# Last quad's gate and up products with the weights as stationary operand, small parts in thirds, no products of ones in the routing

### What is the reference?

```python
for layer in range(DEPTH):
    hn = rmsnorm(h, norm_mix[layer])
    mix = mixer_ab(hn, ...) if layer % 2 == 0 else mixer_cd(hn, ...)   # input products, recurrences, concat @ w_out
    h = h + mix
    h = h + hier_moe(rmsnorm(h, norm_ffn[layer]), ...)
return rmsnorm(h, norm_final)

def hier_moe(xf, ...):            # xf: 256 x 1024
    # top-1 group of 4, top-2 experts of its 8, weights combine[token, expert]
    for e in range(32):
        hid = jax.nn.silu(xf @ w_gate[e]) * (xf @ w_up[e])       # w_gate, w_up: 1024 x 256
        y = y + combine[:, e:e + 1] * (hid @ w_down[e])           # w_down: 256 x 1024
```

### Which lines change?

The last quad of each layer uses the weights as the stationary operand (128x128, strided by two) and the gathered tokens as the 32 moving columns, expert by expert, so its hidden values come out transposed; the transposes of the combine weights move between gate and up. The small parts of layer 0's output projection are made in thirds, and the head transposes stand after the first token block's products. The norms of layer input multiply by a diagonal matrix of the row factors. ScalarE's first norm waits for eight fills and not for all constants. The 16 products of ones in the routing go.

```diff
@@ -262,6 +262,7 @@
         bu_ps = pairs[2].rearrange("p b (h k c) -> p k h b c", h=2, k=2)
         gate_ps, up_ps = bank[2][:, 0:FF], bank[3][:, 0:FF]
         hidT_ps, q_ps = bank[2][:, 0:T], bank[3][:, 0:T]
+        q_last = bank[0][:, 0:T]
 
 
         loaded = [sem(f"loaded{s}") for s in range(SLOTS)]
@@ -803,7 +804,7 @@
                 sc.activation(s5[:, 6, :], s5[:, 1, :], ACT.Tanh, scale=0.5).then_inc(s5_act, 1)
 
 
-            act.wait_ge(consts, 1)
+            act.wait_ge(pool_step, 8)
             norm(0)
             for k, w in ((1, norm_ffn[0]), (2, norm_mix[1]), (3, norm_ffn[1])):
                 act.dma_start(NW[:, k, :], w.rearrange("(p c) -> p c", p=P)).then_inc(small_in, 16)
...
@@ -878,7 +879,10 @@
                         act.wait_ge(arg_ready, h + 1)
                         sc.activation(DEC[:, h], DEC[:, h], ACT.Exp).then_inc(decay_ready, 1)
 
-            for q in range(OUT0 + 1, OUT0 + 4):
+            split_hi(OUT0 + 1)
+            act.wait_ge(conv_ready, NH)
+            mix_hi(MT0, MT_hi, NH + 2, 2 * NH)
+            for q in range(OUT0 + 2, OUT0 + 5):
                 split_hi(q)
             for b in range(NB):
                 act.wait_ge(hT_psum, b + 1)
@@ -886,7 +890,7 @@
                               ACT.Copy).then_inc(mt_ready, 1)
             act.wait_ge(mt_ready, NB)
             mix_hi(MT0, MT_hi, 0, NH)
-            for q in range(OUT0 + 4, OUT1):
+            for q in range(OUT0 + 5, OUT1):
                 split_hi(q)
             norm(1)
             moe(0)
@@ -1008,7 +1012,7 @@
                         v.reciprocal(rinv[:, j:j + 1], rms[:, j:j + 1]).then_inc(rinv_ready, 1)
                         continue
                     d.then(v.reciprocal(rinv[:, j:j + 1], rms[:, j:j + 1]))
-                    v.tensor_scalar(XN[:, b, :], H[:, b, :], rinv[:, j:j + 1], None, ALU.mult).then_inc(xn_ready, 1)
+                    v.tensor_scalar(XN[:, b, 0:P], ident[:, :], rinv[:, j:j + 1], None, ALU.mult).then_inc(xn_ready, 1)
 
             def norm_columns(k):
                 if k == 0:
@@ -1377,6 +1381,15 @@
                     dve.wait_ge(*sems.count("q_psum", at))
                     v.tensor_copy(Q.rearrange("p b t -> p (b t)"), q_ps).then_inc(sems.of("q"), 1)
 
+                def last_hidden(at, wait_up):
+
+                    dve.wait_ge(*main.count("q_psum", at))
+                    for b in range(NB):
+                        v.tensor_copy(Q[:, b, :], q_last[:, b * P:(b + 1) * P]).then_inc(main.of(("ht", "q")[b]), 1)
+                    dve.wait_ge(*main.count("silu", at))
+                    wait_up()
+                    v.tensor_tensor(HT.rearrange("p c t -> p (c t)"), SG, up_ps, ALU.mult).then_inc(main.of("hid"), 1)
+
                 n0 = NQ * layer
                 onehot(0, main, 0)
                 choice_weights(layer)
@@ -1389,10 +1402,12 @@
                         further_lists(layer)
                         further_blocks(layer)
                     _, _, u_n, u_done = experts_of[layer][i][1][QE - 1]
-                    hidden(main, n0 + i, lambda: dve.wait_ge(u_done, u_n))
-                    if i + 1 < NQ:
+                    if i == NQ - 1:
+                        last_hidden(n0 + i, lambda: dve.wait_ge(u_done, u_n))
+                    else:
+                        hidden(main, n0 + i, lambda: dve.wait_ge(u_done, u_n))
                         gathered(main, n0 + i + 1)
-                    transposed(main, n0 + i)
+                        transposed(main, n0 + i)
                     if layer == 0 and i in preparation:
                         preparation[i]()
                 def add_experts(b, n):
@@ -1526,17 +1541,20 @@
                                                   scalar=PT[:, 48 + 4 * k + j:49 + 4 * k + j], in1=GC[:, j, :],
                                                   op0=ALU.mult, op1=ALU.add))
                 v.tensor_tensor(MT0[:, NH + j, :], GC[:, j, :], GB[:, j, :], ALU.mult).then_inc(conv_ready, 1)
-            split_lo(OUT0)
-            mix_part(1, MT0, MT_hi, MT0_lo, NH, 2 * NH)
+                if j == 2:
+                    split_lo(OUT0)
+                    mix_part(1, MT0, MT_hi, MT0_lo, NH, NH + 2)
             split_lo(OUT0 + 1)
+            mix_part(2, MT0, MT_hi, MT0_lo, NH + 2, 2 * NH)
             split_lo(OUT0 + 2)
             dve.wait_ge(copied0, 12)
             dve.wait_ge(small_in, 4 * 16)
             gate_weight(SO)
             head_scale(0, HN, SO)
             split_lo(OUT0 + 3)
-            mix_part(2, MT0, MT_hi, MT0_lo, 0, NH)
-            for q in range(OUT0 + 4, OUT1):
+            split_lo(OUT0 + 4)
+            mix_part(3, MT0, MT_hi, MT0_lo, 0, NH)
+            for q in range(OUT0 + 5, OUT1):
                 split_lo(q)
             d.then(v.memset(LT, 0.0))
             add_out(0, *outs0[-1][1:])
...
@@ -1718,10 +1736,14 @@
                         pe.wait_ge(h_ready, 2 * (k - 1) + b + 1)
                     else:
                         pe.wait_ge(xn_ready, 2 * k + b + 1)
-                    xc = (H if k in (1, 3) else XN)[:, b, :].rearrange("p (q c) -> p c q", c=KC)
+                    xc = H[:, b, :].rearrange("p (q c) -> p c q", c=KC)
                     for g in range(2):
                         for c in range(4):
-                            ins = tp(bank[2 * b + g][:, c * P:(c + 1) * P], xc[:, 4 * g + c, :], ident[:, :])
+                            to = bank[2 * b + g][:, c * P:(c + 1) * P]
+                            if k in (1, 3):
+                                ins = tp(to, xc[:, 4 * g + c, :], ident[:, :])
+                            else:
+                                ins = mm(to, xc[:, 4 * g + c, :], XN[:, b, 0:P], start=True, stop=True)
                         ins.then_inc(xt_psum, 1)
 
             def unit(s, use):
@@ -1778,10 +1800,10 @@
                     for b in ((0,) if stop else range(NB)):
                         for n in range(2):
                             ins = products(b, n, k)
+                        if k == b == 0 and between:
+                            between()
                     if not stop:
                         ins.then_inc(half_used if k == 0 else done[s], 1)
-                    if k == 0 and between:
-                        between()
                 if stop:
                     ins.then_inc(out_psum, 1)
                     for n in range(2):
@@ -1812,7 +1834,6 @@
                     ins = mm(bank[6][:, b * (NG + E):(b + 1) * (NG + E)], LT[:, b * P:(b + 1) * P], fold[:, :],
                              start=True, stop=True)
                 ins.then_inc(logit_psum, 1)
-                keep_warm(16, bank[7])
 
                 pe.wait_ge(choice_ready, layer + 1)
                 mm(bank[5][:, 0:E], before[:, :], MM[:, 0], start=True, stop=True)
@@ -1853,6 +1874,26 @@
                             if c == KC - 1:
                                 finish(ins, k, r)
 
+                def last_gate_or_up(k, at, weights, wait_loaded, finish):
+
+                    for r in range(QE):
+                        wait_loaded(k, r)
+                        w = weights[k][r].rearrange("p (c q f) -> p c f q", c=KC, f=2)
+                        for f in range(2):
+                            for c in range(KC):
+                                if k == r == f == 0 and c % 4 == 0:
+                                    pe.wait_ge(*main.count("xg", at, c // 4))
+                                ins = mm((up_ps if k else gate_ps)[:, f * P + r * CAP:f * P + (r + 1) * CAP],
+                                         w[:, c, f, :], XG[:, c, cols_of[r]], start=c == 0, stop=c == KC - 1)
+                        finish(ins, k, r)
+
+                def last_transposes(at):
+
+                    pe.wait_ge(*main.count("onehot", at, 1))
+                    for b in range(NB):
+                        tp(q_last[:, b * P:(b + 1) * P], SW[:, b], ident[:, :])\
+                            .then_inc(main.of(("ht_psum", "q_psum")[b]), 1)
+
                 def transposes(sems, at):
 
                     pe.wait_ge(*sems.count("hid", at))
@@ -1903,10 +1944,10 @@
                     def signal(ins, b, n):
                         ins.then_inc(main.of("acc_psum") if n else left_acc, 1)
 
-                    pe.wait_ge(*main.count("ht", at))
+                    pe.wait_ge(*main.count("q", at))
+                    pe.wait_ge(*main.count("hid", at))
                     pe.wait_ge(left_in, 16 * QE * (layer + 1))
                     down_half(0, main, weights, finish)
-                    pe.wait_ge(*main.count("q", at))
                     combine_half(0, main, at, False, True, signal)
                     for r in range(QE):
                         wait_loaded(2, r)
@@ -1946,19 +1987,21 @@
                     weights = [[tile for tile, _, _, _ in units] for units in plan]
                     wait_loaded = lambda k, r: pe.wait_ge(plan[k][r][1], 16 * plan[k][r][2])
                     finish = lambda ins, k, r: ins.then_inc(plan[k][r][3], 1)
```

(36 more changed lines are left out.)

### What does the profiler show before the change?

How to read it: one execution, slowest core, us unless ns; L and a number is a source line. 1 busy time by engine, 2 the same in 40 slices (tenths; PEclk the granted TensorE clock), 3 DMA queues, 4 the chain that set the end, 5 groups by cost and what they waited for, 6 DMA issues and landing times.

```text
span 712.6 us, 13454 instructions
## 1 busy us (share of the span) xinstructions
PE 604.2 (85%) x5881; PEld 434.8 (61%) x5881; DVE 303.0 (43%) x701; ACT 189.8 (27%) x274; POOL 97.2 (14%) x69
## 2 busy tenths in 40 slices
PE   7999998999997696866799989999999788766954
PEld 6999996874554253443398877888655345343531
DVE  3611277572352415720279989766711111010104
ACT  4545365522200000003353123766000000000004
POOL 4786600000000000240000066000000000000000
PEclk9999999999998899989999999999999998989989
DMA  9979464899999999999992752679799999999992
GB/s 280 335 225 397 175 240 175 289 376 424 419 422 420 421 418 419 422 420 414 366 293 90 278 224 65 244 302 383 301 420 421 420 420 420 420 421 420 421 402 103
DMA packets 71384, 240.96 MB, mean 338 GB/s; under 512 B 15612, under 2 KB 40216, under 8 KB 47768
## 3 DMA queue, kind: packets, MB, share of 16 engines
q1 hardware_dynamic: 70312, 238.44, 85.6%
q10 hardware_dynamic: 1008, 1.59, 0.6%
HBM read 238.96 MB, written 1.05 MB: 337 GB/s over the span
## 4 chain that ended last, share of the span: by engine, by line
PE 40%; SPq 25%; DVE 16%; DMA 11%; issue 3%; ACT 3%; POOL 1%; DVEq 0%; POOLq 0%; ACTq 0%
SPq L541 25%; PE pair L2026 9%; PE pair L1851 6%; PE pair L1772 4%; DMA ring<-in_moe_w_up_dram 4%; DMA arena<-in_moe_w_up_dram 4%; DMA ring<-in_moe_w_gate_dram 4%; PE pair L1872 3%; PE pair L1837 3%; PE pair L1883 2%; PE bank L1772 2%; PE pair L1740 2%; DVE XN L1619 1%; PE pair L2188 1%; PE bank L2164 1%
## 5 line engine op out<-in xcount | busy, mean ns | idle before, releaser
L1851 PE MATMUL pair<-ring,arena 128*32 128x256 f32 x1392 | 139.6, 429 | 40.0 <-DMA ring<-in_moe_w_up_dram 17.1
L1851 PEld LDWEIGHTS pair<-ring,arena 128*32 128x32 f32 x1392 | 72.0, 123 | 77.4 <-issue 60.7
L1371 DVE TENSOR_TENSOR arena<-arena,pair 128x256 f32<-128x256 f32 x16 | 6.7, 421 | 234.7 <-PE pair L1851 234.6
L1851 PE MATMUL pair<-arena 128*32 128x256 f32 x304 | 74.5, 462 | 7.4 <-DMA ring<-in_moe_w_up_dram 6.3
L759 ACT ACTIVATE arena<-pair 128x512 f32<-128x512 f32 x16 | 9.6, 597 | 217.6 <-PE pair L1872 217.6
L1872 PE MATMUL pair<-ring,arena 128*32 128x512 f32 x328 | 60.2, 600 | 5.7 <-DVE arena L1376 2.8
L1837 PEld LDWEIGHTS pair<-arena,XN 128*128 128x128 f32 x512 | 58.4, 192 | 6.9 <-issue 5.8
L1837 PE MATMUL pair<-arena,XN 128*128 128x128 f32 x512 | 61.4, 278 | 1.0 <-DVE arena L1345 1.0
L2026 PE MATMUL pair<-hi_parts 128*128 128x256 f32 x208 | 60.1, 289 | 1.2 <-DVE ring_lo L1060 1.2
L644 POOL TENSOR_TENSOR ring_lo<-ring,hi_parts 128x1024 fp32r<-128x1024 f32 x23 | 57.0, 2490 | 26.5 <-ACT hi_parts L826 26.2
L826 ACT ACTIVATE hi_parts<-ring 128x1024 fp32r<-128x1024 f32 x42 | 43.4, 1054 | 27.8 <-PE pair L2026 17.6
(11 more groups left out here) (480 smaller groups left out, 1219.3 us busy)
## 6 DMA issues: line engine op xcount, KB each, us to landing
ring<-in_moe_w_gate_dram SPq DMA_DIRECT2D x48, 1024.0 KB, 22.4
ring<-in_moe_w_up_dram SPq DMA_DIRECT2D x39, 1024.0 KB, 26.0
ring<-in_moe_w_down_dram SPq DMA_DIRECT2D x36, 1024.0 KB, 26.1
ring<-in_ab_w_in_dram SPq DMA_DIRECT2D x14, 1024.0 KB, 11.4
arena<-in_moe_w_down_dram SPq DMA_DIRECT2D x11, 1024.0 KB, 19.0
arena<-in_moe_w_up_dram SPq DMA_DIRECT2D x11, 1024.0 KB, 23.6
ring<-in_cd_w_in_dram SPq DMA_DIRECT2D x10, 1024.0 KB, 12.6
arena<-in_moe_w_gate_dram SPq DMA_DIRECT2D x8, 1024.0 KB, 26.6
```

What stands on the lines that cost most here:

```text
L1851: ins = mm((up_ps if k else gate_ps)[cols_of[r], :], XG[:, c, cols_of[r]], w[:, c, :], start=c == 0, stop=c == KC - 1)
```

### How long did it take before?

| what | value |
|---|---|
| time, median of 3 | 712.59 us (712.2 to 714.22) |
| profiled execution: its time, its span | 714.43 us, 712.6 us |
| TensorE (PE) busy | 604.2 us, 85% |
| weight loads of TensorE (PEld) busy | 434.8 us, 61% |
| VectorE (DVE) busy | 303.0 us, 43% |
| ScalarE (ACT) busy | 189.8 us, 27% |
| DMA | 240.96 MB, mean 338 GB/s |
| mean granted clock of TensorE | 0.948 |

### What did the forecast say?

The prediction took TensorE's work in each expert layer's last quad, where it had waited for weights, to set the end. It summed 712.6 + 10.5 + 9.5 - 3 - 1.5 + 1 to 728.6 and forecast 728 us, range 720 to 736.

### What happened to the run time?

New time over old: 1.116, so slower.

The changed kernel takes 796.0 us (median of 4 runs, 794.06 to 800.09) against 713.4 us; the ratio is 1.116, with a 95% interval of 1.111 to 1.122. It is slower by 82.6 us, where 15 were forecast. The profiled execution took 794.06 us with a span of 792.3 us; the mean granted clock fell from 0.948 to 0.89.

What follows compares the result with a forecast made beforehand.

Steps and rivals of the forecast that it cites:

- 128 products at 0.22 us make 28.2 us, and each tail loses about 10 us: Last quad of each layer: gate and up products bound by weight load; down starts +10.5 us (layer 0), +9.5 us (layer 1).
- the half clock of the old up products: Layer 1's last quad before the change: up products start at 688.56 us at 1.2 GHz and take 6.33 us.
- work unit by unit can't hide 28 us: Last quads: starting each unit as its weights land can't hide 28 us of turned gate and up products.
- Diagonal products in the norms at +1 us: Norms of layer input: transposes that become products with a diagonal cost +1 us.
- Products of ones at about 0: Routing: taking the products of ones out changes the time by about 0.
- The output projection in thirds and the earlier first norm at -4.5 us: Layer 0's output projection starts some 2 us earlier and the weight stream moves with it, -3 us; earlier first norm, -1.5.

### Why was the prediction wrong?

The main cause of the measured 82.6 us is the clock of TensorE under the turned products of the last quads. With weights as the stationary operand and 32 moving columns, TensorE is busy without a gap and the granted clock still falls from 1.00 to 0.50 (1.2 GHz) a few microseconds into the quad; each product then takes 0.42 us (27.15 us for 64). The run that tells it: the same 64 products with the moving operand repeated to 128 columns stay at granted clock 1.00, take 15.1 us, and bring the kernel from 796.0 to 750.1 us, although four times the columns pass through. Which property of 32 columns the clock answers to is not shown.

Point by point, with the forecast's terms:

- **The step that failed: 128 products at 0.22 us make 28.2 us, and each tail loses about 10 us.** The count and the rate at full clock were right: eight such products measured by themselves took 1.80 us, 0.225 us each. What was wrong is that this rate was carried from a few products in the routing, which ran at granted clock 1.00, to 50 us of nothing else, where it was 0.42 us. The two quads were forecast at +20 us; with the last quad alone put back the kernel takes 725.6 us, so they cost 70.4 us. The split: 24.5 us is the turned form at full clock (750.1 against 725.6 us, measured with 128 columns), near the 20 forecast, and 45.9 us is the clock (796.0 against 750.1 us). The forecast named the half clock of the old up products, which start after an idle stretch, but had no term for a lower clock under steady work.
- **That work unit by unit can't hide 28 us** held. The down products started 53.1 and 52.1 us after the quad's first product, against 19.3 and 20.3 us in the kernel before from where TensorE came free for it.
- **The lower clock behind the quad** was in no term. In the kernel before with the turned quad alone, the left half of down took 3.68 and not 1.97 us and its combine 2.07 and not 1.11, and that kernel took 789.3 us. So the turned quads added to the kernel before cost 75.9 us, and taken out of the changed kernel they give back 70.4 us.
- **Diagonal products in the norms at +1 us** were the second miss: 9.4 us (725.6 against 716.1 us with the transposes back). The forecast gave no row for this term. An fp32 product is two instructions where a transpose is one, and the norm reads the stationary operand at a stride of 8 elements: measured by itself at full clock, eight products take 1.79 us at stride 1, 1.89 at stride 2, 3.73 at stride 4 and 3.81 at stride 8, while eight transposes at stride 8 take 0.88 us. Sixteen products in a norm thus take 7.9 us where 16 transposes take 2.05 us. Of the 5.8 us between them the stride is about 4.3 us, an estimate (at the pace of stride 1, 16 products would take 3.6 us).
- **Products of ones at about 0** were the third: 4.8 us by the medians (716.1 against 711.3 us with them back), about 6 us by the ratios to the kernel before. They are not on the chain themselves, since VectorE's choice lasts as long. Without them TensorE idles for 4 us, the clock stands at 0.50 when the counts and the gather come, and the gather of layer 1 takes 5.7 and not 3.85 us.
- **The output projection in thirds and the earlier first norm at -4.5 us** had the right sign and were half to three quarters of it. With everything else put back the kernel takes 711.3 us, 2.4 us less than the one before by the medians and 3.4 us by the ratio (0.9953, interval 0.9933 to 0.9973). The first product with the layer's input starts 1.1 us earlier (10.60 against 11.66 us), where 1.5 was forecast. Layer 0's expert norm starts 4.1 us earlier (131.40 against 135.54 us), but layer 0's last down products only 1.6 us earlier (343.35 against 344.93 us): the up products of the last quad wait for their weights in both, and the stream runs at 419 to 420 GB/s through the experts in both, so most of the gain is lost there.

The forecast's own sum has a slip: 712.6 + 10.5 + 9.5 - 3 - 1.5 + 1 is 729.1 us and not 728.6, half a microsecond beside a miss of 68. The parts as measured, 70.4 + 9.4 + 4.8 - 2.4 = 82.2 us, come near the 82.6 of the whole change because they were taken out one after the other, so this sum confirms nothing by itself; another order would split it otherwise, as the 75.9 against 70.4 us for the turned quads shows.

Two rivals for the main cause are out. The weight stream beside the products is not it: the clock and the pace stay the same in a stretch where the DMA engines move nothing (747 to 760 us). The stride of two in the weights is not it either: the kernel with 128 columns has the same stride and loads in 196 ns, and by itself stride 2 costs 5% over stride 1.

The Trainium skill, page "TensorE: Matmul & The Clock Gate", section "What's actually happening", says that the clock is gated by how busy TensorE has been lately, and knows two levels. The two levels agree with the trace (0.50 and 1.00). That an engine which is busy keeps the higher one does not hold here, if busy is what the profile calls so: PE was busy 13.00 of 13.00 us at 0.50. There the measurement decides.

The same page, section "LDWEIGHTS (loading the stationary operand)", states a load time of the number of columns divided by 1.2, in ns: an estimate of 107 ns for 128 columns. The measured pace of 1.80 us for 16 loads at stride 2, 112 ns each, agrees at granted clock 1.00. At 0.50 it is 27.15 us for 128 loads, 212 ns each, and at strides 4 and 8 about 235 ns each at 1.00; there the measurement decides.

### What carries over to other kernels?

Price a row of products by rows that last as long, at the clock that this very form keeps, and not by a few instances inside other work: a form in which the weight load sets the pace and few columns stream can lose half the clock while the engine shows as fully busy. The form that looks wasteful can be the faster one: here the same products with four times the columns cut 46 us, and the old form with the few tokens as the stationary operand, four experts side by side, was better than both. Before a transpose is turned into an fp32 product, count the instructions (two against one here) and look at the stride of its stationary operand, and before idle-looking filler products go, look at the clock of what follows them.

### What did the runs show of the hardware?

- A busy TensorE at the lower clock: fp32 products of a 128x128 stationary with 32 moving columns, back to back, brought the granted clock from 1.00 to 0.50 in both layers (by 331 us in layer 0, where they start at 327.91), and it stayed there for the 45 us and more that they went on. With 128 columns it stayed at 1.00.
- The pace of these weight loads went with the granted clock: 112 ns for each load at 1.00 with 32 columns (118 ns with 128), 212 ns at 0.50.
- An fp32 stationary operand read at a stride of 4 or 8 elements loads at half the pace of stride 1 or 2 (eight products in 3.73 and 3.81 us against 1.79 and 1.89 us) at full clock. Transposes at stride 8 didn't show it (0.88 us for eight, one instruction each).
- Without the products of ones TensorE idled from about 490.7 to 494.6 us in layer 1's routing, and the work behind it ran at 0.50.
